# Stick-breaking attention walked by head pair and up to 512 keys instead of by four heads and 128 keys

### What is the reference?

```python
z = einsum('bqhd,bkhd->bhqk', q, k) * 64 ** -0.5
earlier = k_pos[None, :] < q_pos[:, None]
log_keep = where(earlier, log_sigmoid(-z), 0.0)
log_w = log_sigmoid(z) + cumsum(log_keep, axis=3, reverse=True) - log_keep
out = einsum('bhqk,bkhd->bqhd', where(earlier, exp(log_w), 0.0), v)
ob = rms_norm(out, onorm_b)                     # per head
merged = concatenate([oa, ob]); x = x + gate * rms_norm(merged @ w_out)
```

### Which lines change?

A step is now (query tile, head pair c, chunk of one to four key blocks); a tile with t blocks is cut into ceil(t/4) nearly equal chunks, and all loops are written out. There are 4 steps in tile 0 (160 keys: the 128 cached ones and the 32 new ones side by side) and 160 in the others.

- Scores: per head of the pair one matmul of K = 64 rows and up to 512 columns, straight from `a_qin` and `keysT`, head e in rows 64e to 64e+63 of the array (row tiles), each into a bank of its own. `a_QZ` and the mask addition on DVE are gone. In the first step of a (tile, pair) two more matmuls add `ident` x `mask` to the newest columns.
- Keep: ACT writes sigmoid(-z) back into the score bank in PSUM; the scan reads it there. It starts from the last product of the chunk before, in `prod`, which is laid out so that chunks follow each other; its second operand is a tile of zeros. No carry tile, no carry copy.
- Weights and transposes: up to 512 keys of one head per POOL product, up to 4 transposes per head.
- Output: transposed. Weights are `values` (64 columns), moving is `a_AT` (128 queries); head e goes to PSUM partitions 64e to 64e+63 (column tiles).
- Norm: ACT copies each pair's output to `o_raw` (`take`), POOL squares it, PE sums the squares (`sum_squares`: 4 matmuls), DVE `mean`, POOL the power, PE spreads the roots (`spread_roots`: 8 matmuls), DVE `normalise`, store into the new `obT_d`, transposed.
- `mixed`: only the 4 blocks of part A are transposed and copied; part B is loaded transposed into `mB`. Its loops on PE, ACT and SP are written out.

```diff
+                    for e in range(2):
+                        after(pe, s_scan[e], n - 1)
+                    for e in range(2):
+                        half = slice(e * DD, (e + 1) * DD)
+                        mm = nc.tensor.matmul(Z[n % 2][e][0:rows, 0:width], q_in[tile % 2][half, c, 0:rows],
+                                              KT[half, c, first * P:first * P + width], start=True, stop=(i > 0))
...
+                    if i == 0:
+                        for e in range(2):
+                            nc.tensor.matmul(Z[n % 2][e][0:rows, width - rows:width], g.ident[0:rows, 0:rows], mask[0:rows, 0:rows],
+                                             start=False, stop=True).then_inc(s_z[e], 1)
...
+                    for kb, keys in parts:
+                        for e in range(2):
+                            head = 2 * c + e
+                            mm = nc.tensor.matmul(acc[c % 2][e * DD:(e + 1) * DD, 0, 0:rows], V[0:keys, first + kb, head * DD:(head + 1) * DD],
+                                                  AT[e][n % 2][0:keys, kb, 0:rows], start=(i == 0 and kb == 0),
...
+                for n in range(STEPS):
+                    if n in sums:
+                        pe.wait_ge(s_take, PAIRS * (sums[n] + 1) + 1)
+                        sum_squares(sums[n])
+                    if n in spreads:
+                        pe.wait_ge(s_take, PAIRS * (spreads[n] + 1) + 2)
+                        spread_roots(spreads[n])
+                    if n + 2 < STEPS:
+                        score(n + 2)
+                    turn_over(n, 0)
+                    turn_over(n, 1)
+                    if n > 0:
+                        weigh(n - 1)
...
+                    nc.scalar.activation(beta[e][n % 2][0:rows, 0:width], z, ACT.Sigmoid, scale=SCALE).then_inc(s_beta[e], 1)
+                    nc.scalar.activation(z, z, ACT.Sigmoid, scale=-SCALE).then_inc(s_keep[e], 1)
...
+                for n in range(STEPS):
+                    squash(n, 0)
+                    squash(n, 1)
+                    if n > 0:
+                        evict(n - 1)
+                    if n in takes:
+                        take(*takes[n])
...
+                    V3.tensor_tensor_scan(prod[e][0:rows, at:at + width][:, ::-1], Z[n % 2][e][0:rows, 0:width][:, ::-1], zeros[0:rows, 0:width],
+                                          prod[e][0:rows, at + width:at + width + 1] if i > 0 else 1.0, ALU.mult, ALU.add).then_inc(s_scan[e], 1)
...
+                for n in range(STEPS):
+                    scan(n, 0)
+                    scan(n, 1)
+                    if n in sums:
+                        mean(sums[n])
+                    if n > 0:
+                        evict(n - 1)
+                    if n in spreads:
+                        normalise(spreads[n])
...
-                    for k in range(KT):
+                    for k in range(KA):
                         tr = nc.tensor.transpose(p_m[:, k, 0:n], m[0:n, k * P:(k + 1) * P], g.ident[0:n, 0:n])
...
+                        rows = mT[:, k, 0:n] if k < KA else mB[turn % 2][:, k - KA, 0:n]
```

More of the change, by code:

```diff
@@ L1334, in sticks @@
-    s_q, s_qz = g.sem("a_q"), g.sem("a_qz")
+    s_set, s_mask, s_turned, s_ready = g.sem("a_set"), g.sem("a_mask"), g.sem("a_turned"), g.sem("a_ready")
     pair = lambda name: [g.sem(f"a_{name}{a}") for a in range(2)]
[L1336 to L1339, removed]
@@ L1350, in sticks @@
[L1350 to L1356, removed]
@@ L1357, in sticks @@
[L1357 to L1403, removed]
+        sel = g.sb("a_sel", [P, 2], at=life)
+        zeros = g.sb("a_zeros", [P, WIDE], at=life)
+        q_in = [g.sb(f"a_qin{b}", [P, PAIRS, P], at=life) for b in range(2)]
@@ L1453, in _ @@
                 pe.wait_ge(s_new, 48)
[L1455 to L1459, removed]
-                    if isinstance(i, int) and i == 0:
-                        pe.wait_ge(s_qz, 2 * (turn + 1))
-                        if isinstance(turn, int) and turn == 1:
-                            pe.wait_ge(s_kv, 32 * g.TILES)
-                    after(pe, s_beta[a], g0 + i)
-                    for h in range(HS):
-                        head = a * HS + h
-                        mm = nc.tensor.matmul(Z[a][0:n, h, :], QZ[b][:, head, 0:n], KT[:, head // 2, bass.ds(key * P, P)],
-                                              start=True, stop=True)
-                    mm.then_inc(s_z[a], 1)
@@ L1722, in mixed @@
+                for n in range(STEPS):
+                    weights(n, 0)
+                    weights(n, 1)
+                    if n in squares:
+                        square(squares[n])
+                    if n in sums:
+                        root(sums[n])
+                square(TILES - 1)
+                root(TILES - 1)
 def mixed(nc, g):
@@ L1760, in turns @@
         def turns(eng, body):
-            for turn in range(3):
+            for turn in range(g.TILES + 3):
                 body(turn)
-            with eng.Fori(3, g.TILES + 1) as turn:
-                body(turn)
-            body(g.TILES + 1)
-            body(g.TILES + 2)
         def there(turn):
@@ L1787, in load @@
                     sp.dma_start(x[0:n], g.x[1] if grp else g.x[0][at, :]).then_inc(s_x, 16)
-                load(0)
-                with sp.Fori(1, g.TILES + 1) as turn:
+                for turn in range(T17):
                     load(turn)
```

458 lines of the change are left out of this document (230 added, 228 removed).

### Where does the old version spend its time?

The page is one execution under the profiler, slowest core; times in us unless marked ns, Lnnn a source line. Parts: engine busy times, 40 slices in busy tenths (PEclk is TensorE's granted clock), DMA queues, the critical chain, the costliest instruction groups (busy, mean ns, idle before and its releaser), DMA issues. The chain is left out here.

```text
span 4143.1 us, 61305 instructions
## 1 busy us (share of the span) xinstructions
PE 3547.7 (86%) x20635; PEld 2350.9 (57%) x20636; DVE 1634.5 (39%) x2863; ACT 842.6 (20%) x1731; POOL 806.3 (19%) x741
## 2 busy tenths in 40 slices
PE   5799999999968888867888989899459999999970
PEld 1454444444557777757888988555235555545530
DVE  0121121213046556557888888433401111111126
ACT  0021111111011111113444555322100000000001
POOL 0000000000033333324544444200120000000014
PEclk8679998989969999978999999999779999999995
DMA  7311111100112332220000002133547675975428
GB/s 269 141 34 41 56 43 53 43 38 38 44 48 67 90 91 77 75 64 21 15 10 10 5 10 85 43 117 121 221 162 257 257 278 179 396 291 192 142 78 299
DMA packets 226989, 466.58 MB, mean 113 GB/s; under 512 B 22092, under 2 KB 64740, under 8 KB 225908
## 3 DMA queue, kind: packets, MB, share of 16 engines
q1 hardware_dynamic: 168696, 326.82, 22.9%
q10 hardware_dynamic: 45856, 100.48, 6.5%
q0 software_dynamic: 12384, 38.59, 2.8%
HBM read 354.81 MB, written 111.02 MB: 112 GB/s over the span
## 5 line engine op out<-in xcount | busy, mean ns | idle before, releaser
L569 PE MATMUL p_pm<-hT,w_in 128*128 128x512 f32 (+1 forms) x1600 | 627.9, 560 | 8.3 <-ACT hT L464 5.3
L2231 PE MATMUL e_pgu<-e_wgu,e_xT 128*64 128x256 f32 x5184 | 598.1, 384 | 15.6 <-DMA e_wd<-in_w_down 6.8
L2231 PEld LDWEIGHTS e_pgu<-e_wgu,e_xT 128*64 128x64 f32 x5184 | 368.8, 138 | 243.6 <-issue 74.3
L569 PEld LDWEIGHTS p_pm<-hT,w_in 128*128 128x128 f32 x1600 | 314.7, 221 | 319.8 <-issue 316.4
L1613 DVE TENSOR_TENSOR_SCAN a_prod<-a_keep,a_carry 128x516 f32<-128x516 f32 (+1 forms) x276 | 424.6, 1538 | 34.7 <-issue 29.2
L1701 POOL TENSOR_TENSOR a_A<-a_prod,a_beta 128x512 f32<-128x512 f32 (+1 forms) x276 | 343.7, 1249 | 417.6 <-DVE a_prod L1613 266.6
L1469 PE MATMUL a_z<-keysT,a_QZ 128*128 (+2 forms) x2208 | 330.1, 296 | 40.5 <-DVE a_QZ L1660 39.2
L1469 PEld LDWEIGHTS a_z<-keysT,a_QZ 128*128 128x128 f32 (+1 forms) x2208 | 289.3, 203 | 45.6 <-issue 27.8
L2244 PE MATMUL e_py<-e_wd,e_hT 128*64 128x512 f32 x1296 | 309.7, 598 | 0.0
L1501 PE MATMUL a_acc<-values,a_AT 128*128 (+2 forms) x2208 | 291.7, 278 | 0.0
L1501 PEld LDWEIGHTS a_acc<-values,a_AT 128*128 128x128 f32 (+1 forms) x2208 | 283.8, 201 | 0.5 <-issue 0.2
(11 more groups left out here) (313 smaller groups left out, 4199.1 us busy)
## 6 DMA issues: line engine op xcount, KB each, us to landing
e_wgu<-in_w_gate SPq DMA_DIRECT2D x32, 2048.0 KB, 8.5
e_wgu<-in_w_up SPq DMA_DIRECT2D x32, 2048.0 KB, 15.0
e_wd<-in_w_down SPq DMA_DIRECT2D x32, 2048.0 KB, 16.4
w_ada<-in_w_ada SPq DMA_DIRECT2D x12, 2048.0 KB, 15.6
y_d<-e_y_ ACTq DMA_DIRECT2D x162, 128.0 KB, 3.5
y_d<-d_zero SPq DMA_DIRECT2D x16, 1280.0 KB
w_in<-in_w_in ACTq DMA_DIRECT2D x8, 1796.0 KB, 9.1
conv_d<-conv_out ACTq DMA_DIRECT2D x48, 256.0 KB, 2.0
```

What stands on the lines that cost most here:

```text
L569: mm = nc.tensor.matmul(p_mm[j % BANKS][:, 0:n], w[:, k, col:col + P], hT[:, k, 0:n], start=(k == 0), stop=(k == KT - 1))
L2231: mm = nc.tensor.matmul(p_gu[i][t * HB:(t + 1) * HB, 0:2, :], rows, g.w_gu[:, buf, :, k, cols], start=(k == 0), stop=(k == KT - 1))
```

### What were the times without the change?

| | us |
|---|---|
| median of 3 runs (lowest, highest) | 4143.38 (4139.52, 4146.36) |
| the profiled execution | 4144.93 |
| its span, first to last instruction | 4143.1 |
| mean granted TensorE clock | 0.91 |
| PE busy | 3547.7 (86%) |
| PE weight loads busy | 2350.9 (57%) |
| DVE busy | 1634.5 (39%) |
| ACT busy | 842.6 (20%) |
| POOL busy | 806.3 (19%) |

### Faster or slower?

Run time went down by 6.8%.

The changed kernel takes 3860.4 us (median of 4 runs, 3856.77 to 3863.31) where the kernel before took 4143.05 (4 runs, 4139.52 to 4146.36): 0.9317 of its time, interval 0.9301 to 0.9334. That is 283 us less where 243 were forecast, and inside both ranges, 3850 to 3950 and 3820 to 4010, near the lower end of the narrower one. The profiled execution has 3863.31 us, with a span of 3861.6.

A forecast was written before the change was run, and what follows sets the result against it. PE was taken to set the pace, with DVE close behind. 4144.9 - 231 (attention steps) + 2 (tail) - 14 (`mixed`) = 3902, so 3900 us as median; range 3850 to 3950, the wider one 3820 to 4010.

The forecast's parts named there:

- PE's sum: PE's four-block step: scores 0.97, transposes 0.87, weighing 0.88, three shape changes 0.4, together 3.12 us; three blocks 2.48.
- rival 1: Scores on PE: row tiles run in turn, steps 4.1 and 3.25 us, total 4000 us; chance 0.12.
- The price of a change of shape: PE, three times per step: a change of the array's shape costs 0.10 to 0.14 us, three 0.4 us.
- The scan: DVE's scan for four blocks, one operand from PSUM: 1.21 us, the lower bound, not stretched by POOL.
- Rival 3: DVE's scan still meets POOL: 1.53 and 1.2 us, steps 3.95 and 3.15, +71 us, total 3971; chance 0.06.
- DVE, ACT, POOL: Four-block step: DVE 3.23 us, ACT 2.97 to 3.23, POOL 2.36 and hidden.
- The mask: First steps on PE: four passes priced at 0.44 us, 0.35 of it counted, 60 x 0.35 = 21 us.
- The attention stage as a whole: Attention steps: 570 us where 801 were, 231 us less.
- Clock: Attention steps: 20 us for the lower granted clock, as small tiles come first again.
- rival 4: PE's clock falls to 1.2 GHz because PE waits in every step; total 4270 us, slower than before; chance 0.06.
- Turn-taking: Attention steps: 0.17 us added to the slowest engine, DVE at 3.23, making 3.4 us for four blocks.
- Tail and `mixed`: After the last weighing +2 us; a `mixed` turn 17.0 us instead of 17.9, 14 us less in the stage.

The follow-up runs named there:

- the last experiment: Mask and its identity in bfloat16, against the changed kernel with the weight taken as a difference of neighbouring products (ACT's `a_beta` gone): 3822.43 us, 0.9228.

### Why was the prediction right, and where it was off?

**What bound the kernel.** Right. PE set the pace before, and it does after: taking a third of ACT's work away gained 14 us, while additions on PE lengthened the stage by most of their own price (scores in turn 112 of 118 us, columns in turn 40 of 52, a change of shape 15 where 16 to 23 were given).

**PE's sum.** Right to 0.02 us: 0.97 + 0.87 + 0.88 + 0.4 = 3.12 was forecast, and the steps without waits last 3.10, in the changed kernel as in the last experiment; three blocks were put at 2.48 and take 2.46. Its parts: the starts of one group to the next are 1.06 us for scores (with the change behind them), 1.02 for transposes and 1.02 for weighing in the timeline of the last experiment. That the sum fits so well is in part luck: three changes at 0.09 instead of 0.13 us take 0.1 off, and the first pass of the transposes and of the weighing, whose slot is 0.17 and 0.16 us instead of 0.11, puts 0.1 back. Row tiles, the part that no row showed, run together as the column tiles of the earlier trace rows did, and rival 1 fell. Its price was somewhat too high: the run with the rows in turn took 3996.5 us where 4000 was given for it, but 22.6 of that are the two blocks in `experts`.

**The price of a change of shape.** 0.10 to 0.14 us was read from the earlier trace rows; one more costs 0.093. That TensorE drains when its tiling mode changes (the Trainium skill, TensorEngine Tiling (Array Packing), Key Properties) agrees with this; without that price the steps of 3.10 us would be 2.8.

**The scan.** Right at the lower bound: 1.21 forecast, 1.21 and 1.27 measured. Rival 3 fell, and the run with keep in SBUF showed what was avoided. Of the rule cited from the Trainium skill (SBUF — State Buffer, Who interferes with whom) both halves hold: one operand from SBUF, 1.27 us beside POOL; two, 1.57. What the prediction didn't count is that POOL's products suffer more than the scan: its rival 3 priced the return of the contention at 71 us, from the scan alone, and 86 was measured.

**DVE, ACT, POOL.** Right that they fit under PE. But DVE's own step is shorter than the 3.23 us that were forecast for it. In the timeline of the result it goes from copy to copy in 2334.11 - 2331.16 = 2.95 us with the scans back to back; two scans of a later chunk take 0.06 more each, so 3.0 to 3.1. Three-block steps leave it more room (two scans of 1.00 and a copy of 0.54, 2.54 us, of the 2.99 that such a step of tile 9 lasts with all that belongs to it), and its share of the middle is 83% where 90% was forecast. Writing back into PSUM takes ACT 611 ns, writing to SBUF 606, so it costs nothing.

**The mask.** 21 us forecast, 22.8 measured.

**The attention stage as a whole.** 570 us forecast, 537 measured; this is where 33 of the 40 us lie. By the prediction's own prices PE's work alone is 442 us of steps (3.12 x 80, 2.48 x 68, 1.8 x 8, 1.2 x 8), 28 of masks (0.44 x 64) and 33 of norms (2.05 x 16), 503 in all. The forecast laid 67 us on that, 20 for the clock and 47 for turn-taking and POOL's power; measured are 34. The mechanism held; what was mis-sized is what was added to PE's own work, in two terms:
- *Clock.* I took the loss of the stage before over, 20 us. In the first 41.9 us the clock is 0.74, so 0.26 x 41.9 = 11 us, and from there it is 1.00 instead of 0.94 to 0.98. The prediction had seen that the clock could fall (rival 4) and not that it could rise. Where the 0.94 of before came from stands in its trace. Between tile changes its clock was 1.00, too; at nearly every tile change it fell to the lower level, 0.50, for 3 to 7 us. Two neighbouring stretches of the kernel before, and the group of scores that begins in the second, with PE's hole before it:

```profile
2206.30:2250.70 44.40, 42.96 (x370) 41.37 (x368) 39.89 (x49) 24.42 (x46) 22.77 (x20) 1.00 0.04 12
2250.70:2257.50 6.80, 5.52 (x26) 5.53 (x27) 2.32 (x6) 0.91 (x2) 0.20 (x1) 0.50 0.00 0
```

```profile
2251.98 2.07 PE L1469 MATMUL a_z<-keysT,a_QZ 128*128 x8 [1.87 <-DVE a_QZ L1660]
```

All 19 low stretches between 1900 and 2620 us come in or just behind such a hole of PE of 1.6 to 2.5 us, though not every hole is followed by one. The changed kernel has no wait of PE above 1.4 us between 1846.7 and 2352 us and no low stretch there. That the holes are the cause is likely by this and not shown, as no experiment varied them alone. PE's share of busy time alone is not it: with keep in SBUF PE is busy 88% of the middle, as in the kernel before, in waits of 1.4 us at most, and the clock is 0.98:

```profile
1900.00:2300.00 400.00, 352.66 (x3024) 229.82 (x3026) 335.09 (x346) 160.94 (x363) 334.07 (x236) 0.98 0.05 14
```

- *Turn-taking.* "I add 0.17 us to the slowest" was laid on DVE's 3.23 us and made 3.4, 0.28 above PE's sum. With DVE at 3.0 to 3.1 PE is the slowest, and the quoted step without a mask lasts 3.29 us. PE is idle for 21.3 us from the first score to the last weighing, 17.9 of them waiting for the scan; with the 11 us of the clock that is 32 of the 34. Of the norm's 2.5 us a tile the 0.45 for POOL's power was too much: the power takes 1.64 us now, not the 2.43 and more of before, and PE waits for it 0.2 us in total.

The smallest tiles show the clock's part at work. Tile 1, four steps of one block, takes 12.0 us, 3.0 a step instead of 1.6, and its stretch is:

```profile
1831.25:1843.29 12.04, 12.04 (x74) 9.14 (x72) 4.37 (x14) 4.69 (x26) 3.76 (x9) 0.50 0.09 24
```

PE is busy in all of it, at 0.50 of the clock. So this is no wait of the chain from scores to transposes; 12.04 x 0.50 = 6.0 us of full clock is about the 6.4 that were forecast, and the other 6 are among the 11 us above.

**Tail and `mixed`.** +2 us forecast between the last weighing and the first `x_pm`: 9.9 us before, 12.3 after. A turn of 17.0 us forecast, 16.95 measured; the stage is 16 us shorter (first to last start of `x_pm` 268.8 against 284.8 us), forecast 14.

**The sum.** 264 us of the attention steps and 16 of `mixed`, less 2 of the tail, are 278 of the 282 by which the two profiled executions differ. Of the last 4, 3 lie in `experts`, which the change doesn't touch: from the first to the last column-tiled pass it is 958.6 us where it was 961.5, with the same 81 blocks. Why is open.

### What carries over to other kernels?

Where matmuls use half of the array's rows or columns, two of them side by side take little more than half the time (1.13 us for 1.95 with row tiles); put them next to each other in the program, since column tiles that stood apart overlapped only in part; count the passes of one group, add 0.1 us for each change of the array's shape, and that sum is the step as soon as the other engines have a little room. Put the chunk as long as a bank allows: the fixed part of a step was 0.66 us here. And before a scan or product on DVE reads two operands from SBUF beside a busy POOL, look for one that can stay in PSUM, since both engines pay.

### What did the runs show of the hardware beyond the forecast?

- Column tiles that stand apart in the program still overlap, by 4 float32 passes: 16 passes took 1.58 us, neither the 1.09 of pairs nor the 1.96 of passes in turn.
- In the contention of a scan with POOL, POOL lost more: 1036 to 1614 ns for its subtraction of 512 elements, against 1269 to 1567 for the scan.
- The granted clock of the middle of the stage was 1.00 where it had been 0.94, and the low stretches of before stood at PE's holes of 1.6 to 2.5 us at tile changes, which the changed kernel doesn't have. With the holes gone both the idle time and the low stretches are gone; that the one brings the other is likely, not shown.
- A mask product in bfloat16 ahead of transposes took 0.12 us to the next group where the float32 one took 0.55.
- A matmul with both operands in bfloat16 leaves one pass where one in float32 leaves two (128 records instead of 256 for the same 128 matmuls).
